# Channel phase of a hybrid decoder layer: attention slots placed closer together

**Profile.** How to read it: one execution, slowest core, us unless ns; L and a number is a source line. 1 busy time by engine, 2 the same in 40 slices (tenths; PEclk the granted TensorE clock), 3 DMA queues, 4 the chain that set the end, 5 groups by cost and what they waited for, 6 DMA issues and landing times.

```text
span 3008.6 us, 44189 instructions
## 1 busy us (share of the span) xinstructions
PE 2596.1 (86%) x18107; PEld 1571.7 (52%) x18107; DVE 1163.6 (39%) x2657; ACT 873.1 (29%) x1546; POOL 268.3 (9%) x300
## 2 busy tenths in 40 slices
PE   6899451458999868999898999899899989899999
PEld 3455241454555433655444555444465535678887
DVE  3345223424456614656531544521344432132222
ACT  3232112314565324543321432211333201121111
POOL 0011100001111001211001111000120100100000
PEclk9899755558999989999999999999999999999999
DMA  5354715436555454556674333434333344323232
GB/s 147 130 178 138 72 34 119 117 107 201 186 171 167 152 164 146 186 195 194 206 236 149 111 116 118 124 113 150 106 130 111 98 124 146 110 78 99 92 99 83
DMA packets 340079, 406.39 MB, mean 135 GB/s; under 512 B 79983, under 2 KB 271855, under 8 KB 338096
## 3 DMA queue, kind: packets, MB, share of 16 engines
q1 hardware_dynamic: 339888, 403.70, 43.6%
HBM read 296.40 MB, written 107.23 MB: 134 GB/s over the span
## 4 chain that ended last, share of the span: by engine, by line
PE 63%; DVE 6%; DMA 3%; ACT 3%; issue 2%; SPq 1%; POOL 0%; POOLq 0%; DVEq 0%; ACTq 0%
PE core_dense L2384 53%; PE core_spare L2490 2%; DMA core_js<-scratch_sums 2%; PE core_spare L2478 2%; PE core_spare L2501 1%; PE core_spare L2466 1%; PE core_dense L2409 1%; PE core_spare L2531 1%; DVE core_r L2136 1%; DVE core_col L2254 1%; DVE core_h L2159 1%; DVE core_u L2132 1%; PE core_spare L2553 1%; PE core_spare L2559 0%; PE core_spare L2567 0%
## 5 line engine op out<-in xcount | busy, mean ns | idle before, releaser
L2384 PE MATMUL core_dense<-core_u,core_ring 128*128 128x512 f16 (+2 forms) x4800 | 880.5, 343 | 23.8 <-DVE core_u L2132 23.8
L2384 PEld LDWEIGHTS core_dense<-core_u,core_ring 128*128 128x128 f16 x4800 | 469.5, 99 | 401.6 <-issue 28.0
L2384 PE MATMUL core_dense<-core_r_hi,core_ring 128*128 128x512 f16 (+2 forms) x2560 | 652.8, 341 | 2.5 <-DVE core_h L2159 2.5
L2384 PE MATMUL core_dense<-core_r_lo,core_ring 128*128 128x512 f16 (+2 forms) x1280 | 436.7, 341 | 0.0
L2384 PEld LDWEIGHTS core_dense<-core_r_hi,core_ring 128*128 128x128 f16 x2560 | 251.8, 98 | 200.6 <-issue 10.4
L2384 PE MATMUL core_dense<-core_pu,core_ring 128*128 128x512 f16 x1152 | 268.1, 390 | 24.2 <-DMA core_pu<-scratch_u 17.2
L2159 DVE SCALAR_TENSOR_TENSOR core_h<-core_dense,core_h 128x512 f32<-128x512 f32 (+2 forms) x160 | 94.5, 591 | 494.2 <-PE core_dense L2384 494.1
L2001 ACT ACTIVATE core_r<-core_dense 128x512 f32<-128x512 f32 (+2 forms) x160 | 82.9, 518 | 583.5 <-PE core_dense L2384 583.4
L2147 DVE TENSOR_TENSOR core_r<-core_r 128x512 f32<-128x512 f32 (+2 forms) x160 | 94.7, 592 | 368.7 <-ACT core_r L2001 368.7
L539 PE MATMUL tok_prod<-tok_w_hi,tok_u 128*128 128x512 f16 (+1 forms) x768 | 200.3, 351 | 0.0
L2384 PEld LDWEIGHTS core_dense<-core_pu,core_ring 128*128 128x128 f16 x1152 | 115.3, 101 | 157.9 <-issue 21.6
(11 more groups left out here) (339 smaller groups left out, 3122.2 us busy)
## 6 DMA issues: line engine op xcount, KB each, us to landing
core_ring<-scratch_kept_w SPq DMA_DIRECT2D x264, 512.0 KB, 3.7
scratch_kept_w<-core_ring SPq DMA_DIRECT2D x72, 512.0 KB, 5.3
core_qkv<-out_tok SPq DMA_DIRECT2D x48, 384.0 KB, 5.0
core_w_raw<-in_w_up SPq DMA_DIRECT2D x32, 512.0 KB, 4.5
core_w_raw<-in_w_down SPq DMA_DIRECT2D x32, 512.0 KB, 4.5
out_tok<-tok_tok SPq DMA_DIRECT2D x16, 644.0 KB, 3.0
smp_kc<-in_c_kt SPq DMA_DIRECT2D x8, 1152.0 KB, 8.0
smp_v<-in_c_v SPq DMA_DIRECT2D x8, 1152.0 KB, 5.0
```

The costliest lines, as they stand in the source:

```text
L2384: ins = pe.matmul(bank, w[:, k, part, :], s, start=first and j == 0, stop=last and j == 2, skip_group_check=True)
```

**Timings so far.**

| what | value |
|---|---|
| median of 3 runs | 3014.73 us (3011.99 to 3016.62) |
| profiled execution | 3010.46 us, span 3008.6 us |
| TensorE busy | 2596.1 us (86%) |
| VectorE, ScalarE, GpSimd busy | 1163.6, 873.1, 268.3 us |
| mean granted TensorE clock | 0.918 of full speed |

**Reference program.**

```
u = rmsnorm(h);  proj = u @ w_in                 # q, k, v of A and C; z; xbc; dt
oa = banded_attention(qa, ka, va, window=128)    # with sinks (kind 0)
oc = combine(dilated attention (128,1), (512,4), (2048,16))   # kinds 1, 2, 3
xbc = silu(causal_dwconv(xbc, width=4))          # 1024 channels
y, state = ssd_chunked(xs, dt, A, B, C)          # scan over chunks of 128
ob = rmsnorm((y + d_skip * xs) * silu(z))        # z: 512 channels
h = h + concat(oa, ob, oc) @ w_out
h = h + square(relu(rmsnorm(h) @ w_up)) @ w_down
```

**Modification.** The kind 3 slots stand 1 half group apart in place of 1.5, the slots of the first block 1.5 apart in place of 2. Scan and joins keep their distances and follow directly, so the last slot falls at about half group 70 in place of 87. The store of the convolution's last rows and the first three loads of x, issued at the last join before, are issued at the last SiLU.

```diff
             at = 1.0
             for slot in att_slots(0, att_end[0]):
                 beside[int(at)].append(slot)
-                at += 1.5
+                at += 1
             for slot in att_slots(att_end[0], att_end[1]):
                 beside[int(at)].append(slot)
-                at += 2
+                at += 1.5
...
                     elif kind == "scan" and i == 2 and b % 4 == 3:
                         load_sums(b - 3)
-                    elif kind == "turn" and b == 3:
+                    elif kind == "silu" and b == 3 and i == 2:
                         sp.wait_ge(conv_done, KT * 4)
                         sp.dma_start(io["p_conv"], halo[:, :, :]).then_inc(conv_out, 16)
                         for j in range(XR):
                             load_x(0, j)
```

**Predicted.** TensorE was taken to bound the channel phase, its own work unchanged and only its waits and the hand-over changing. Crowding +8, hand-over +5 and SiLU -4 summed to +9 us, giving 3024 us, 8 times in 10 within 3013 to 3036.

**Outcome.** The edit cost 0.55% of the run time.

The changed kernel took 3031.57 us (median of 5 runs, 3029.17 to 3038.38), the kernel before 3016.62 us beside it (3011.99 to 3017.71): a ratio of 1.0055, 95% interval 1.0041 to 1.0070. The medians lie 15 us apart; the ratio, by itself, stands for 16.6 us. The profiled execution took 3032.09 us.

A forecast was written before the change was run, and what follows sets the result against it.

The forecast's parts named there:

- crowding: Channel phase: seven more tight slots wait for softmax behind a VectorE convolution, roughly 1.2 us each, +8 us.
- the hand-over: Phase end to next stage: convolution state and three x loads stand ahead of the z store on its queue, +5 us.
- SiLU: Channel phase: two more SiLUs fall where there are no slots, so their waits are saved, -4 us.
- The joins: Joins in the channel phase wait for their own chain, 9.0 us over four, and keep it.
- The prediction's way to a faster kernel: Joins' 9.0 us halve beside z columns, SiLU waits go, slack absorbs crowding: about 3006 us; faster by over 0.2%, chance 0.12.

**Why the prediction was right, and where its steps were wrong.**

The forecast was 3024 us, slower with a chance of 0.58, within 3013 to 3036. Measured were 3031.57 us against 3016.62 beside it, 0.55% slower (interval 0.41% to 0.70%). Direction and range held; the three terms of its sum, +8 us for crowding, +5 for the hand-over and -4 for SiLU, did not come out at their sizes. Part of it is luck: with the hand-over at its measured 1.1 us the same sum would have been +5 us, under the 6 us (0.2%) from which the forecast called a change slower.

**The main cause.** An attention slot is a group of attention matmuls placed between two half groups (12 matmuls each) of the channel phase. With one half group (2.6 to 2.75 us) between slots, TensorE waits for softmax when a long piece of other work stands ahead of it on VectorE or ScalarE, where the program's order is kept: a convolution (three taps, 2.3 to 2.8 us), a SiLU with its two table loads (4.5 us) or the dt chain (small operations that prepare the scan). These waits grew by 10.6 us (from 9.6 to 20.2), and the phase by 15.65. The cause was shown by taking the pieces away. With the convolution put behind the slot on VectorE, the closer spacing cost 0.35% instead of 0.55% (1.0008 of the kernel before, against 0.9973 for the same order at the old spacing). With the convolution behind the slot, SiLU left out and the dt units moved to later columns, it cost nothing that could be measured: 2996.62 us at the new spacing, 2997.11 at the old, where one wait of 1.18 us behind dt was left.

**Crowding, said to cost 8 us: the right mechanism, sized too small.** It counted seven more slots with one half group before them and a convolution ahead, at 1.2 us each. In kind 3 (the 19 slots that come first) the trace has 7.4 us more of waits (15.58 against 8.22), and in the first block (the 15 slots after them) 3.3 more (4.61 against 1.33), 10.6 together. Of the 15.58 us only 7.09 are behind convolutions alone, in four slots of 1.58 to 1.84 us; the rest is behind SiLUs and dt. It left the clock out: after one wait of 1.84 us the granted clock was 0.60 for 4.2 us, and the slot there took 3.52 us in place of 2.07, though after an equal wait earlier it stayed at 1.00. Over the phase TensorE was busy 2.8 us more for the same work.

**SiLU, said to give back 4 us: almost nothing came back.** The step took it that SiLUs past the last slot save their waits. In kind 3 the waits behind SiLUs grew, from 3.5 us (0.56 + 2.94) to 5.26 us (2.45 + 0.55 + 2.26). Before, two of these SiLUs of 4.5 us had more room before the next slot and cost 0.56 us and nothing; at a spacing of one half group the slack that hid them is gone, and they cost 3.0 and 2.26 us. In the scan's slots, which moved to other columns, the waits fell from 5.1 to 3.1 us; that SiLU has a part in these is seen from the runs without it, which have 1.4 us there at either spacing. The loss and the gain about cancel.

**The hand-over to the output projection, said to cost 5 us: far too large.** The three x loads do stand ahead of the z store, and its issue came 2.9 us later after the phase's last matmul (12.0 against 9.1), but the store then landed in 6.56 us in place of 7.99. The gap between the phase's last matmul and the projection's first grew from 25.92 to 27.04 us. With these DMAs moved alone the kernel took 3019.36 us beside 3020.09 (ratio 0.9996, interval 0.9987 to 1.0005).

**The joins, said to keep their 9.0 us of waits: right.** The joins (the last four steps of side work in the phase) waited 9.5 us, although they now lie beside columns without a convolution. Other work did not set it: with the convolution behind the slots, SiLU left out and dt moved, they still waited 6.9 and 9.3 us. The prediction's way to a faster kernel, in which half of these waits went, did not come.

**Not in the sum: the start of the phase.** A wait of 7.0 us for weights became one of 10.0 us for q, k and v. The two DMA waits show up with the same kind 3 spacings in all other runs (8.1 to 9.3 us at one half group, 6.9 to 7.4 at 1.5), so 1 to 3 us go with the tighter spacing there; no run took this wait away, and how it arises was not tried.

**What to carry to other kernels.**

An engine that works in order and sets the time gains nothing from getting its side work earlier, unless it waited for it at the end; closer slots only use up the slack that hid other engines' longer pieces. Before moving slots together, compare the gap between two of them with the longest piece that stands ahead of the slot's chain on each other engine (here 2.6 to 2.75 us with 2.3 to 2.8 and 4.5 us), not with the mean load: VectorE and ScalarE were each about half busy here (209 and 193 of 413 us). And try the order on those engines first: putting the convolution behind the slot made the kernel before 0.27% faster, with no slot moved.

**What the runs showed of the hardware.**

In the changed kernel a wait of TensorE of only 1.84 us was followed by a slower stretch: granted clock 1.00 through the wait, 0.60 in the 4.2 us after it, 0.98 then, a mix of its two levels of 1.2 and 2.4 GHz. The slot behind the wait took 1.45 us more than its neighbour, so this wait cost nearly twice its length. It is no rule: after an equal wait of 1.84 us that ended at 722.29 the clock stayed at 1.00. Nor did fewer waits mean less lost to the clock: with the convolution put behind the slot at the new spacing, the waits at attention slots fell from 20.2 to 10.5 us and TensorE's busy time stayed (364.82 and 364.74 us). What decides between the two outcomes, no run here shows. The Trainium skill, page "TensorE: Matmul & The Clock Gate", section "What's actually happening", says that the throttled state is the default and that activity releases it; the fall to 0.60 and the return to 0.98 agree with that, and the wait that ended at 722.29 shows that an idle stretch of this length need not bring the fall.

The three taps of a convolution took 2.33 us where GpSimd was idle and 2.76 us where it was splitting v into a high and a low half. In the changed kernel, timeline of 766.5 to 773 us:

```profile
768.82 0.73 POOL L1890 TENSOR_TENSOR core_v_hi<-core_qkv,core_ones 128x256 f16<-128x256 f32 x1 [4.46 <-PE core_spare L2466]
769.63 0.66 POOL L1892 TENSOR_TENSOR core_v_lo<-core_qkv,core_v_hi 128x256 f16<-128x256 f32 x1
```

The first tap was issued at 769.64, just behind the second of these, and a single tap takes between 750 and 1192 ns in that part of the trace. The Trainium skill, page "SBUF — State Buffer", section "SBUF: two separate sides", says that VectorE operations with two SBUF inputs and GpSimd operations that read SBUF exclude each other on a shared pair of ports. The 0.43 us point that way, though the second split ran for 0.66 us. So does the reverse order in the kernel before, where a split that began during a third tap (732.68) took 1.16 us in place of 0.73 and the convolution kept its 2.33. No run here took GpSimd's work away.
